# A two-layer encoder on one core: the first layer's beginning rebuilt

### What is the reference?

```python
def rms_norm(x, g):
    xf = x.astype(jnp.float32)
    y = xf * lax.rsqrt(jnp.mean(xf * xf, axis=-1, keepdims=True) + NORM_EPS)
    return (y * g.astype(jnp.float32)).astype(x.dtype)

def hybrid_layer(x, ...):
    h = rms_norm(x, norm_g)
    proj = jnp.einsum('bsd,dc->bsc', h, w_in)
    (a_q, a_k, a_v, a_g, a_lf, a_lb,
     b_q, b_k, b_v, b_g,
     c_q, c_k, c_v, c_g, merge) = jnp.split(proj, split_points(), axis=-1)
...
    la_f = heads(jax.nn.log_sigmoid((a_lf @ gla_gate_up[0] + gla_gate_b[0]).astype(f32)) / GLA_TAU, GLA_HEADS)
    la_b = heads(jax.nn.log_sigmoid((a_lb @ gla_gate_up[1] + gla_gate_b[1]).astype(f32)) / GLA_TAU, GLA_HEADS)
```

### Which lines change?

- The row of low-rank weights is stored packed (its first 256 of 1024 columns), loaded as 128 KB instead of 512 KB, and split by GpSimd into columns 0 to 31 (high) and 32 to 63 (low); GpSimd sets the other 64 columns of its tile to zero at the start.
- In the first layer the low-rank products stand between the means of squares; `first_values` there has none.
- ScalarE squares tiles 2 to 7, GpSimd tiles 0 and 1. VectorE adds the squares of tiles 0 to 5 in pairs, so the means take 5 sums instead of 8.
- VectorE makes the low part of the first unit of weights, GpSimd those of the second and third.
- ScalarE runs one small square before the input arrives. TensorE runs three products on zeros before the first mean.
- SyncE issues the first rows of weights of a layer before the layer's parameters.

```diff
@@ -253,7 +253,7 @@
         act_free = sig("act_free", len(BY_ACT) * NG, 2)
-        xsq_done = sig("xsq_done", KT)
+        xsq_done = sig("xsq_done", KT, 0)
         xr_done = sig("xr_done", 1)
         rx_ready = sig("rx_ready", 1)
@@ -302,6 +302,8 @@
         sq_low_done = sig("sq_low_done", 2)
         s_mean = sig("s_mean", 0)
+        pair_added = sig("pair_added", 0)
+        first_low = sig("first_low", 0)
         dve_grp = sig("dve_grp", 15 + steps_of_weights())
         ab_normed = sig("ab_normed", 1)
@@ -321,6 +323,8 @@
         out_pool = sig("out_pool", 3)
         pool_high = sig("pool_high", ROWS_LAYER)
+        s_blank = sig("s_blank", 0)
+        first_squares = sig("first_squares", 0)
...
         sent = [sig(f"sent{m}", 16) for m in range(PAIRS)]
@@ -347,6 +351,10 @@
         last_out, last_mean = [proj[1], score[0]], [mbank, turn[0]]
         last_r, last_r_copied = [turn[1], obank], [score[1], proj[0]]
+        def low_rank_raw():
+            return raw_w[:, arrival(0)[0], 0:2, :].rearrange("p a c -> p (a c)")
...
         def uh(k):
@@ -437,14 +445,17 @@
             for L in range(DEPTH):
...
+                for n in range(RAW if L == 0 else 0, RAW + 1):
+                    sp.wait_ge(*split_done.at(L, n + 1 - RAW))
+                    if n:
+                        unit(L, n, arrival(n)[0])
+                    else:
+                        sp.dma_start(low_rank_raw(), w_d[L * ROWS_LAYER, :, 0:2 * P]).then_inc(loaded[arrival(0)[0]].sem, 16)
                 sp.wait_ge(*y_read.at(L * NG, 0))
                 sp.dma_start(par[:, :], par_d[L, :, 0:C_DL]).then_inc(s_par.sem, 16)
                 sp.wait_ge(*gstored[0].at(L * NG, 0))
                 sp.dma_start(gstage[:, 0, 0:4 * HD], par_d[L, :, C_DL:NPAR]).then_inc(s_par.sem, 16)
-                for n in range(RAW if L == 0 else 0, RAW + 1):
-                    sp.wait_ge(*split_done.at(L, n + 1 - RAW))
-                    unit(L, n, arrival(n)[0])
                 if L:
                     sp.wait_ge(*x_ready.at(L, 0))
@@ -481,6 +492,8 @@
         def _(pool):
             pool.sem_inc(split_done.sem, RAW)
+            pool.memset(wh[:, OUT_SLOT[0], :, 4 * RANK:P].bitcast(F32), 0.0).then_inc(s_blank.sem, 1)
+            pool.wait_ge(*s_blank.at(0, 1))
...
             def split_high(L, i, n, slot, free):
@@ -511,16 +524,23 @@
                 pool.wait_ge(*tile_done.at(L, OUT_TILE + 5 - LAYER_TILES))
                 apart(pool)
-                pool.tensor_scalar(wh[:, OUT_SLOT[0], :, :], raw_w[:, arrival(0)[0], :, :], 1.0, 1.0, ALU.mult, ALU.mult).then_inc(pool_high.sem, 1)
+                high_cols, low_cols = slice(0, 2 * RANK), slice(2 * RANK, 4 * RANK)
+                low_rank_src = low_rank_raw().rearrange("p (k c) -> p k c", k=KT)
+                pool.tensor_scalar(wh[:, OUT_SLOT[0], :, high_cols], low_rank_src, 1.0, 1.0, ALU.mult, ALU.mult).then_inc(pool_high.sem, 1)
                 pool.wait_ge(*pool_high.at(L, 1))
                 apart(pool)
-                rest_cols = slice(2 * RANK, 4 * RANK)
-                pool.tensor_tensor(wh[:, OUT_SLOT[0], :, rest_cols], raw_w[:, arrival(0)[0], :, rest_cols],
-                                   wh[:, OUT_SLOT[0], :, rest_cols].bitcast(F32), ALU.subtract).then_inc(split_done.sem, 1)
+                pool.tensor_tensor(wh[:, OUT_SLOT[0], :, low_cols], low_rank_src,
+                                   wh[:, OUT_SLOT[0], :, high_cols].bitcast(F32), ALU.subtract).then_inc(split_done.sem, 1)
                 if L == 0:
+                    pool.wait_ge(*s_x[0].at(0, 16))
+                    apart(pool)
+                    for e in range(2):
+                        pool.tensor_tensor(six[:, sq_slot(e), :], x[:, e, :], x[:, e, :], ALU.mult).then_inc(first_squares.sem, 1)
                     for n in range(1, 4):
                         split_high(L, 0, n, OUT_SLOT[n], OUT_TILE + 5 + n - LAYER_TILES)
-                    for n in range(1, 4):
+                    pool.wait_ge(*first_low.at(0, 1))
+                    pool.sem_inc(split_done.sem, 1)
+                    for n in range(2, 4):
                         split_low(L, 0, n, OUT_SLOT[n])
                 else:
@@ -589,15 +609,18 @@
         def _(act):
             act.sem_inc(act_free.sem, 2)
+            act.sem_inc(xsq_done.sem, 2)
             act.sem_inc(wt_ready.sem, 1)
             act.sem_inc(soft_ready.sem, 1)
...
                 act.sem_inc(gstored[s].sem, 16)
             act.dma_start(gain[:, :], gain_d).then_inc(s_gain.sem, 16)
-            for n in range(RAW):
+            act.dma_start(low_rank_raw(), w_d[0, :, 0:2 * P]).then_inc(loaded[arrival(0)[0]].sem, 16)
+            for n in range(1, RAW):
                 slot = arrival(n)[0]
                 act.dma_start(raw_w[:, slot, :, :], w_d[n, :, :].rearrange("p (t c) -> p t c", c=P)).then_inc(loaded[slot].sem, 16)
             act.wait_ge(*s_init.at(0, 1))
+            act.activation(rs[:, 0:2], cst[:, 0:2], ACT.Square)
...
             def high_unscaled(n, e):
@@ -608,12 +631,12 @@
                 act.wait_ge(*x_ready.at(n - 1, e + 1))
                 if e >= 6:
-                    act.wait_ge(*(xacc_done.at(n, e - 5) if n else xpart_done.at(0, e - 4)))
+                    act.wait_ge(*(xacc_done.at(n, e - 5) if n else pair_added.at(0, 1) if e == 6 else xpart_done.at(0, 2)))
                 act.activation(six[:, sq_slot(e), :], x[:, e, :], ACT.Square).then_inc(xsq_done.sem, 1)
...
             def rsqrt_of_x(n):
...
-                act.wait_ge(*(xsum_done.at(n - 1, 1) if n else xpart_done.at(0, KT)))
+                act.wait_ge(*(xsum_done.at(n - 1, 1) if n else xpart_done.at(0, 5)))
                 act.activation(rx, mbank[:, :], ACT.Ln, bias=cst[:, 0:1], scale=P / D).then_inc(act_pre.sem, 1)
                 act.wait_ge(*act_pre.at(n, 1))
@@ -623,8 +646,9 @@
                 if e == 0:
                     act.wait_ge(*s_gain.at(0, 16))
-                square_of_x(0, e)
                 high_unscaled(0, e)
+                if e >= 2:
+                    square_of_x(0, e)
             for dst, src in ((cmask[:, :], cmask_d), (cos[:, :], cos_d), (sin[:, :], sin_d), (gmask[:, :, :], gmask_d),
                              (ident[:, :], ident_d), (lmask[:, :], lmask_d)):
@@ -910,8 +934,23 @@
                 dve.scalar_tensor_tensor(ul(e), x[:, e, :], gain_of(n, e), uh(e).bitcast(F32), ALU.mult, ALU.subtract).then_inc(ul_ready.sem, 1)
...
+            def add_first_pair(m):
+                if m == 0:
+                    dve.wait_ge(*first_squares.at(0, 2))
+                else:
+                    dve.wait_ge(*xsq_done.at(0, 2 * m + 2))
+                a, b = sq_slot(2 * m), sq_slot(2 * m + 1)
+                dve.tensor_tensor(six[:, a, :], six[:, a, :], six[:, b, :], ALU.add).then_inc(pair_added.sem, 1)
             for e in range(KT):
                 low_unscaled(0, e)
+                if e in (1, 3, 5):
+                    add_first_pair(e // 2)
+            dve.wait_ge(*pool_high.at(0, 2))
+            apart(dve)
+            dve.tensor_tensor(wl[:, OUT_SLOT[1], :, :], raw_w[:, arrival(1)[0], :, :], wh[:, OUT_SLOT[1], :, :].bitcast(F32),
+                              ALU.subtract).then_inc(first_low.sem, 1)
...
             def normed(n, k, dst):
@@ -1227,6 +1266,9 @@
             pe.sem_inc(tile_done.sem, LAYER_TILES)
             pe.wait_ge(*s_mean.at(0, 1))
+            zeros = state[:, :, :].rearrange("p n d -> p (n d)")
+            for cols in (S, S, S // 2):
+                pe.matmul(mbank[:, 0:cols], mean[:, :].bitcast(F32), zeros[:, 0:cols], start=True, stop=True)
...
             def x_mean_rest(n):
@@ -1238,12 +1280,14 @@
                 pe.matmul(mbank[:, :], mean[:, :].bitcast(F32), six[:, sq_slot(KT - 1), :], start=False, stop=True).then_inc(xsum_done.sem, 1)
...
-            def x_mean_part(k):
-                pe.wait_ge(*xsq_done.at(0, k + 1))
-                last = pe.matmul(mbank[:, :], mean[:, :].bitcast(F32), six[:, sq_slot(k), :], start=(k == 0), stop=(k == KT - 1))
-                last.then_inc(xpart_done.sem, 1)
-                return last
+            def x_mean_part(m):
+                if m < 3:
+                    pe.wait_ge(*pair_added.at(0, m + 1))
+                else:
+                    pe.wait_ge(*xsq_done.at(0, m + 4))
+                pe.matmul(mbank[:, :], mean[:, :].bitcast(F32), six[:, sq_slot(2 * m if m < 3 else m + 3), :],
+                          start=(m == 0), stop=(m == 4)).then_inc(xpart_done.sem, 1)
...
             def product(dst, slot, ks):
@@ -1279,7 +1323,8 @@
                             pe.wait_ge(*ul_ready.at(L, k + 1))
                             part(b, k, ul(k), wh, False, False)
-                    low_rank(range(4 if L else 0, KT)).then_inc(tile_done.sem, 1)
+                    if L:
+                        low_rank(range(4, KT)).then_inc(tile_done.sem, 1)
                     pe.wait_ge(*s_const.at(1, 0))
                     pe.wait_ge(*rx_ready.at(L, 1))
```

(14 more changed lines are left out.)

### What does the profiler show before the change?

One profiled execution on the slowest core, in us unless ns is written; L12 is line 12 of the kernel. 1 busy time (PEld: TensorE's weight loads), 2 busy tenths in 40 slices (PEclk: granted clock), 3 DMA queues, 4 the chain that ended last, 5 costly groups with the idle time before them and its releaser, 6 DMA issues.

```text
span 1215.0 us, 17501 instructions
## 1 busy us (share of the span) xinstructions
PE 1193.5 (98%) x5764; PEld 975.3 (80%) x5764; DVE 701.6 (58%) x1077; ACT 442.5 (36%) x800; POOL 836.4 (69%) x598
## 2 busy tenths in 40 slices
PE   7999999999999999999999999999999999999997
PEld 5887888788878887788888778887888788777886
DVE  6676328632763375687558852484257434749853
ACT  6425523552354146100253463246314531450011
POOL 5787367737773877688849863976388548856881
PEclk9999999999999999999999999999999999999998
DMA  6333623453344335474234362526252615265621
GB/s 245 99 110 115 183 97 112 130 149 104 112 145 125 121 95 169 151 277 156 92 144 139 101 177 78 159 85 179 75 171 79 198 54 155 91 185 211 231 78 70
DMA packets 119950, 165.39 MB, mean 136 GB/s; under 512 B 73696, under 2 KB 77280, under 8 KB 119520
## 3 DMA queue, kind: packets, MB, share of 16 engines
q1 hardware_dynamic: 96960, 119.83, 30.9%
q10 hardware_dynamic: 22944, 44.98, 11.6%
HBM read 122.83 MB, written 25.17 MB: 122 GB/s over the span
## 4 chain that ended last, share of the span: by engine, by line
PE 94%; DVE 3%; issue 1%; DMA 0%; ACT 0%; POOLq 0%; ACTq 0%; POOL 0%; DVEq 0%
PE proj L1252 56%; PE proj L1356 10%; PE turn L1499 4%; PE score L1499 3%; PE score L1409 2%; PE mbank L1426 2%; PE obank L1426 2%; PE score L1410 2%; PE turn L1419 2%; PE mbank L1499 2%; PE obank L1499 2%; PE proj L1270 1%; PE obank L1445 1%; PE mbank L1244 1%; DVE yl L1163 1%
## 5 line engine op out<-in xcount | busy, mean ns | idle before, releaser
L501 POOL TENSOR_TENSOR wl<-raw_w,wh 128x512 fp32r<-128x512 f32 x352 | 504.9, 1455 | 31.7 <-POOL wh L492 31.7
L1252 PE MATMUL proj<-hh,wh 128*128 128x512 f32 x1016 | 400.8, 394 | 0.5 <-DVE big L1190 0.5
L492 POOL TENSOR_SCALAR wh<-raw_w 128x1024 fp32r<-128x1024 f32 x176 | 217.6, 1236 | 266.7 <-issue 94.1
L1252 PE MATMUL proj<-hh,wl 128*128 128x512 f32 x1016 | 396.4, 390 | 0.0
L1252 PE MATMUL proj<-hl,wh 128*128 128x512 f32 x1016 | 395.9, 390 | 0.0
L1252 PEld LDWEIGHTS proj<-hh,wh 128*128 128x128 f32 x1016 | 190.8, 188 | 40.3 <-issue 1.3
L1252 PEld LDWEIGHTS proj<-hh,wl 128*128 128x128 f32 x1016 | 190.7, 188 | 40.3
L1252 PEld LDWEIGHTS proj<-hl,wh 128*128 128x128 f32 x1016 | 190.9, 188 | 38.4
L612 ACT ACTIVATE six<-big 128x512 f32<-128x512 f32 x23 | 14.4, 626 | 194.2 <-DVE big L1190 194.2
L1001 DVE TENSOR_TENSOR group<-big,group 128x512 f32<-128x512 f32 x24 | 37.5, 1615 | 71.8 <-ACT big L709 71.4
L1041 DVE CUSTOM_DVE_ANT_0 six<-score,lmask 128x512 f32<-128x512 f32 x64 | 42.6, 683 | 57.5 <-PE score L1410 57.5
(11 more groups left out here) (246 smaller groups left out, 1948.7 us busy)
## 6 DMA issues: line engine op xcount, KB each, us to landing
raw_w<-weights SPq DMA_DIRECT2D x175, 512.0 KB, 3.3
gate_scratch<-gstage ACTq DMA_DIRECT2D x48, 256.0 KB, 2.4
six<-gate_scratch ACTq DMA_DIRECT2D x16, 768.0 KB, 4.8
big<-big ACTq DMA_DIRECT2D x64, 128.0 KB, 4.3
yh<-yh ACTq DMA_DIRECT2D x64, 128.0 KB, 2.4
big<-turn_scratch SPq DMA_DIRECT2D x64, 128.0 KB, 3.2
turn_scratch<-w SPq DMA_DIRECT2D x8, 512.0 KB, 4.2
turn_scratch<-group SPq DMA_DIRECT2D x8, 512.0 KB, 3.3
```

What stands on the lines that cost most here:

```text
L492: pool.tensor_scalar(wh[:, slot, :, :], src, 1.0, 1.0, ALU.mult, ALU.mult).then_inc(pool_high.sem, 1)
L501: ins = pool.tensor_tensor(wl[:, slot, half, :], src[:, half, :], wh[:, slot, half, :].bitcast(F32), ALU.subtract)
L1252: last = pe.matmul(dst, a[:, slot, k, :], b[:, k, :], start=(k == 0 and a is wh and b is hh), stop=(k == KT - 1 and a is wl))
```

### How long did it take before?

| | before |
|---|---|
| time, median of 3 | 1217.06 us (1216.42 to 1217.47) |
| the profiled execution: its time / its span | 1216.84 us / 1215.0 us |
| PE busy | 1193.5 us (98% of the span) |
| PEld busy | 975.3 us (80%) |
| POOL busy | 836.4 us (69%) |
| DVE busy | 701.6 us (58%) |
| ACT busy | 442.5 us (36%) |
| chain that ended last | PE 94%, DVE 3%, issue 1% |
| granted TensorE clock, mean | 0.997 |

### What was expected?

TensorE's chain of waits bounds: last mean near 18 us, first values 5.79 us to 24 us, some tenths of waiting, low-weight products ending near 27.2 us, 3.3 us earlier. Forecast 1213.6 us, 8 times in 10 between 1211.2 and 1215.6 us.

### Did it help?

New time over old: 1.005, so close to no change.

| | before | after |
|---|---|---|
| time, median of 6 | 1216.78 us (1216.15 to 1217.47) | 1223.1 us (1221.74 to 1223.42) |
| ratio to before, 95% interval | | 1.005 [1.0037, 1.0063] |
| span of the profiled execution | 1215.0 us | 1220.6 us |
| end of the last mean product | 16.61 us | 23.67 us |
| start of the first values | 17.82 us | 23.11 us |

What follows compares the result with a forecast made beforehand.

Steps and rivals of the forecast that it cites:

- the forecast gain: On TensorE, the first values' products with the low weights end near 27.2 us instead of 30.51 us, 3.3 us earlier.
- With an estimated 1.0 us for each of the 11, the last mean comes near 18 us: First layer's means: VectorE, starting at about 7 us, binds with eight low parts and three additions, 1.0 us each.
- TensorE has the low-rank products for nothing between the means: First layer: 16 low-rank products, 3.7 us, leave TensorE's chain and run between the means, where it waits for squares.
- What it gains in the first 30 us should reach the end: From the change on TensorE is busy almost without gaps, so its 3.3 us lead should last to the kernel's end.
- the forecast 27.2 us: End of the first values' products with the low weights on TensorE, against 30.51 us in the kernel before.
- The strongest way to the other side: GpSimd slows VectorE's 11 steps to 1.36 us; last mean 22 us, low products end 31.0 us, time 1217.6 us.
- The two low units left to GpSimd: First values' low weights: GpSimd needs four steps of 1.26 us, 5.0 us, to 24.5 us; TensorE waits some tenths.
- The second layer was unchanged: Second layer counted as unchanged, since TensorE did not wait for the low-rank row there.

### Why was the prediction wrong?

The prediction was 1213.6 us (1211.2 to 1215.6), faster with a chance of 0.74; measured were 1223.1 us. The main cause: the last product for the means of squares of the first layer (the last mean), behind which the first values stand, ends 7.06 us later (23.67 instead of 16.61 us), and this is paid twice. On TensorE the first values follow at 23.67 instead of 17.82 us, 5.85 us later, and the 3.7 us of low-rank products taken out behind them, with 0.2 us less for the products that stay, make up for only part of it: 1.94 us are lost. And through ScalarE's order the late mean holds up the third block of values, the next on TensorE, for another 1.98 us, and the 48 products behind this wait take 1.84 us more, partly at the lower clock.

Two waits made this loss: the mean waits for GpSimd's two squares, which stand behind the split of the low-rank row, and the third block waits for ScalarE to copy the first two blocks of values out of their banks. With the squares ahead of the split and the copies moved ahead of two scaled tiles, and nothing else, the time fell from 1223.1 to 1216.75 us, that of the kernel before (ratio 0.9998 [0.9988, 1.0008]). But the squares' place is only a part of the mean's lateness: with them ahead of the split alone it still ended at 21.60 us, 4.99 us later than before. By the traces the rest is what the change put ahead of the mean, VectorE's 11 steps and TensorE's products behind the last of them; no run took these away. That is most of why not even the repaired kernel shows the forecast gain: at the end of the products with the low weights it is 29.84 - 27.2 = 2.64 us behind the forecast.

**"With an estimated 1.0 us for each of the 11, the last mean comes near 18 us" failed.** The prediction let VectorE set the end of the means: 11 steps (eight low parts, three additions) from 7 us on. The steps themselves were priced well: VectorE's 11 steps took 1.41 + 1.52 + 2.96 + 0.68 + 1.40 + 0.68 + 1.40 = 10.05 us, 0.91 us each. The first thing left out is a wait: the prediction says that one addition stands "behind GpSimd's squares" and gives this no time. The squares ran from 9.80 to 11.84 us, and VectorE stood idle for 3.85 us before the addition, though the high part of tile 2 had been ready since 5.76 + 1.95 = 7.71 us and a low part could have been made of it. Page "TensorE: Matmul & The Clock Gate" of the Trainium skill, section "Architectural detail: the array is 16× 32×32, not 1× 128×128", says that ScalarE and VectorE take their instructions strictly first in, first out; the trace agrees (this low part started at 13.31 us, behind the addition). With the squares ahead of the split alone, the addition started at 8.50 us, the last mean ended at 21.60 us, and the kernel took 1220.68 us.

**That the mean ends with VectorE's last step, and that TensorE has the low-rank products for nothing between the means, failed too.** The second thing left out is TensorE's own work. In the changed kernel it could not start before the row was split (9.94 us), stopped for the late low part, and from 14.88 to 23.67 us was busy without pause, with steps of 0.43 us until 18 us and 0.23 us from then on. The last low part was there at 18.72 + 1.40 = 20.12 us; the mean ended 3.55 us behind it. So VectorE was not the only engine that bound this stage. The lower clock is not the whole of it: with the squares ahead, the copies moved and more products on zeros TensorE made these steps in 0.23 us each, and the mean still ended 2.93 us behind the last low part (20.26 against 17.33 us). Behind the low part of the seventh tile, for which it waited until 16.72 us, stood three of the five sums and the last low-rank products. So with the squares' wait gone VectorE was done before the forecast 18 us (15.96 + 1.40 = 17.36 us with the squares ahead alone), and the mean came 2.3 to 3.6 us behind that forecast all the same (20.26 to 21.60 us). How much each stretched VectorE step adds was not tried.

**"What it gains in the first 30 us should reach the end" missed a second road.** The prediction followed TensorE's own queue to the end of the products with the low weights, and there its sum came out 1.94 us late instead of 3.3 us early. But the third block also needs a bank emptied by ScalarE, behind six scaled tiles that start from the mean: in the kernel before that copy came in time, now TensorE waited 1.98 us for it and ran the next 48 products in 10.16 instead of 8.32 us. With ScalarE's two copies moved ahead of two of these tiles, both went away (8.32 us, granted clock 1.00) and the kernel took 1219.9 us, 3.2 us less. Even had the mean come at 18 us, this road would have held up half of the gain: from the mean's end to the third block it is 34.43 - 23.67 = 10.76 us in the changed kernel, so 28.8 us by this estimate, later than the forecast 27.2 us. Nor does a lead reach the end: with squares and copies moved and more products on zeros the gate product, the first behind those 48 products, started 1.46 us before that of the kernel before, and the time was 1216.96 us against 1217.04 us. In the profiled execution 1.2 us of the lead went in the second layer, where TensorE waited twice for the softmax's exponentials (1.9 us) instead of once (1.1 us); why stays open.

**The strongest way to the other side named the right stage with too small a price.** By it GpSimd stretches all of VectorE's steps to 1.36 us, the last mean comes at 22 us, and the time is 1217.6 us. Steps beside GpSimd were stretched (1.52 against 0.68 us for the addition), but only three of the 11; the wait and TensorE's own work did the rest.

**What held.** Moving the 3.7 us of low-rank products is worth that much: put back into the first values, with the squares and the copies moved as above, they cost 3.7 us (1220.46 against 1216.75 us). In the changed kernel itself the move was worth nothing measurable (1222.75 us with the products put back), since TensorE would have waited in that time. The two low units left to GpSimd did not hold anything up (done at 21.53 + 5.01 = 26.54 us, needed at 29.4 us). The second layer was unchanged: 5.76 us behind at the first gate product, 5.6 us at the end. The products on zeros did fill idle time only.

### What carries over to other kernels?

When work is handed to an idle engine, ask what stands ahead of it in that engine's queue: a small step behind a transfer is as late as the transfer, and whoever consumes it passes the wait on to everything behind it in its own queue. The last step of the engine that feeds a stage is not the stage's end: add what the engine behind it still has to do. After each move, follow not only the engine that bounds the kernel but every buffer it needs next back to its releaser; a copy that came in time before may wait for the very value that is now late. A gain that is measured as nothing may be there and be covered by a wait: undo the move again once the wait is repaired.

### What did the runs show of the hardware that was not expected?

- A quarter of the bytes came hardly earlier. The low-rank row fell from 512 to 128 KB, but its split started at 8.53 instead of 9.19 us. It was issued at 1.62 us and landed 6.65 us later, while the DMA engines were busy with other transfers too: between 2.79 and 7.42 us their share was 0.97 at 331 GB/s. That this kept it is not shown; no run issued it earlier or alone.
- An idle 2 us cost almost as much again in the clock: behind the wait for ScalarE the mean granted clock was 0.63 for 4.6 us, and 48 products took 10.16 and 10.18 us in the two kernels with that wait, and 8.32 us in those without it. The clock did not fall at once: in the changed kernel the steps stayed at 0.17 us for about 1 us behind the wait, then took 0.32 us until 38.9 us.
- Whether the products on zeros help the clock hung on a little more of them. With the squares ahead of the split and the copies moved, one record each: two and a half (two full products and a half one) ended at 6.61 us, and behind 3.49 us of idle time the low-rank steps took 0.43 us (granted clock 0.51 from 10.10 to 16.07 us); four ended at 7.91 us, and behind 2.70 us of idle time the steps took 0.23 us at once. The time did not show it (1216.96 against 1216.75 us). In the changed kernel's own record the granted clock reads 1.00 in this stage although its steps took 0.43 us: there the length of the steps is the better witness.
- In the changed kernel VectorE's addition took 1.52 us beside GpSimd's work on the weights and 0.68 us without it. Page "SBUF — State Buffer" of the Trainium skill, section "Who interferes with whom", says that a VectorE instruction with two inputs in SBUF contends with a GpSimd instruction that reads SBUF; the trace agrees.
